# Opening products on four feature tiles in 512-column pieces, and queries and keys with both parts of x in one operand

## The diff under test

The DMA queue now brings the first 512 columns of x in one transfer, then four pieces of 128 rows x 512 columns of weights, then the rest of x and the second block (the lower 512 rows of the same columns). The first two blocks are thus halves of the depth k for all 512 query columns. For each k the four feature tiles' high weights meet both parts of x as one moving operand of 512 columns, so the output of a feature tile is a bank with two halves; the low weights are added to the second half. The keys use the same form. A bank pair holds two feature tiles. Instead of one scaling read, ScalarE copies the first half to SBUF, VectorE adds the second half, and VectorE scales the sum in SBUF. The two short spins of TensorE between the first products are gone.

```diff
--- before.py
+++ after.py
@@ -348,7 +348,7 @@
 def x_ready(K, s, c, n):
 
     if s == 0:
-        return K.dma("x1" if n else "xb")
+        return K.dma("x1" if n else "xa")
     if s in (1, 5):
         return K.empty(("pa" if s == 1 else "po", 512 * n, c))
     if s == 3:
...
@@ -409,27 +409,15 @@
         for w in due(*events):
             pe.wait_ge(*w)
 
-    def part_of(j, k):
-
-        return (0, k // 2) if j == 0 else (1, k // 4) if j == 1 else j
-
     def stand_high(out, j, hi, cols, xT, ks, ready, first):
         for k in ks:
-            await_(K.at("w_hi", part_of(j, k)), ready(k))
+            await_(K.at("w_hi", j), ready(k))
             mm(out, hi[:, k, cols], xT[0][:, k, :], first and k == ks[0], False)
             mm(out, hi[:, k, cols], xT[1][:, k, :], False, False)
 
...
     def stand_low(out, j, lo, cols, xT, ks, last):
         for k in ks:
-            await_(K.at("w_lo", part_of(j, k)))
+            await_(K.at("w_lo", j))
             t = mm(out, lo[:, k, cols], xT[0][:, k, :], False, last and k == ks[-1])
         return t
 
@@ -462,47 +450,55 @@
         lo = V.lo[:, j % NS, 0:kt * n].rearrange("p (k n) -> p k n", k=kt)
         return j, hi, lo
 
-    def gemm_a(name, w, c0, n, xT, ready, hook=None, after=None, fill=None):
-
-        kt = xT[0].shape[1]
-        for f in range(0, n, 256):
-            m = min(256, n - f)
-            j, hi, lo = block(w[:, c0 + f:c0 + f + m], kt, m)
-            tile = name + (f,)
...
+    def qk_products(w, ready, after):
+
+        for f in (512, 768):
+            j, hi, lo = block(w[:, f:f + 256], 8, 256)
+            tile = ("qk", f)
+            take(tile, *misc_pair())
+            b = K.pair(tile, 512)
+            for i in range(2):
+                cols = slice(128 * i, 128 * i + 128)
+                for k in range(8):
+                    await_(K.at("w_hi", j), ready(k))
+                    mm(b[:, i, :], hi[:, k, cols], V.hT2[:, k, :], k == 0, False)
+                await_(K.at("w_lo", j))
+                for k in range(8):
+                    t = mm(b[:, i, T:2 * T], lo[:, k, cols], hT[0][:, k, :], False, k == 7)
+                if i == 0:
+                    yield
             t.then_inc(*K.filled(tile))
             K.value["w_used", j] = K.full(tile)
-            if after:
-                after(f)
+            after(f)
             yield
+
+    def first_blocks(w, after):
+
+        outs = []
+        for f in (0, 256):
+            take(("qk", f), *misc_pair())
+            outs += [(K.pair(("qk", f), 512)[:, i, :], slice(f + 128 * i, f + 128 * i + 128)) for i in range(2)]
+        for half in range(2):
+            j, hi, lo = block(w[512 * half:512 * half + 512, 0:512], 4, 512)
+            for k in range(4):
+                there = 4 * half + k
+                await_(K.at("w_hi", (j, k // 2 if j else k)), K.at("h0_hi", there), K.empty(("n0", there)))
+                for out, cols in outs:
+                    mm(out, hi[:, k, cols], V.hT2[:, there, :], there == 0, False)
+            if half == 0:
+                norm_rest(0)
+            for k in range(4):
+                await_(K.at("w_lo", (j, k // 2 if j else k)))
+                for n, (out, cols) in enumerate(outs):
+                    t = mm(out[:, T:2 * T], lo[:, k, cols], hT[0][:, 4 * half + k, :], False, half == 1 and k == 3)
+                    if half and k == 3 and n % 2:
+                        t.then_inc(*K.filled(("qk", 256 * (n // 2))))
+            if half == 0:
+                t.then_inc(*K.up("w_used", j))
+            else:
+                K.value["w_used", j] = K.full(("qk", 256))
+        for f in (0, 256):
+            after(f)
 
     def gemm_up(name, w, c0, n, ready, hook=None):
 
@@ -581,9 +577,9 @@
         if s == 0:
 
             for k in (2 * k2, 2 * k2 + 1):
-                b = take(("n0", k), (k + 4) % 8)
+                b = take(("n0", k), (1, 2, 3, 0)[k % 4])
                 for c in range(2):
-                    for w in due(K.at("ident"), K.dma("xa") if k < 2 else x_ready(K, 0, c, k // 4)):
+                    for w in due(K.at("ident"), x_ready(K, 0, c, k // 4)):
                         pe.wait_ge(*w)
                     t = tr(b[:, c * 128:c * 128 + 128], x[:, c, k * 128:k * 128 + 128])
                 t.then_inc(*K.filled(("n0", k)))
@@ -740,9 +736,8 @@
     def after_qk(f):
         count["qk"] += 1
 
-    g = gemm_a(("qk",), W, 0, 1024, hT, h_ready(0), lambda: norm_rest(0), after_qk, lambda: spin(2))
-    for _ in range(4):
-        next(g)
+    first_blocks(W, after_qk)
+    g = qk_products(W, h_ready(0), after_qk)
 
     def low_rank():
 
@@ -751,7 +746,7 @@
         if not K.counted:
             K.blocks.append((W[:, 3072:3088], 8, 16))
         hi, lo = [a[:, j % NS, 0:1024].rearrange("p (k n) -> p k n", k=8) for a in (V.hi, V.lo)]
-        b = take(("glr", 0), misc())
+        b = take(("glr", 0), 1)
         weights_stand(b[:, 0:256], j, hi, lo, slice(0, 128), hT, range(8), h_ready(0), True, True).then_inc(
             *K.filled(("glr", 0)))
         K.value["w_used", j] = K.full(("glr", 0))
@@ -1507,19 +1502,16 @@
         dve.wait_ge(*w)
     def first_low(i):
 
-        h = (slice(0, 512), slice(512, 1024), slice(1024, 2048))[i]
-        for w in due(K.at("w_hi", (0, i) if i < 2 else 0)):
-            dve.wait_ge(*w)
-        tt(V.lo[:, 0, h], V.raw[:, 0, h], V.hi[:, 0, h].bitcast(F32), ALU.subtract).then_inc(
-            *K.up("w_lo", (0, i) if i < 2 else 0))
-        if i == 2:
-            K.value["w_lo", (0, 2)] = K.value["w_lo", (0, 3)] = K.at("w_lo", 0)
+        h = slice(512 * i, 512 * i + 512)
+        for w in due(K.at("w_hi", (0, i))):
+            dve.wait_ge(*w)
+        tt(V.lo[:, 0, h], V.raw[:, 0, h], V.hi[:, 0, h].bitcast(F32), ALU.subtract).then_inc(*K.up("w_lo_first", i))
+        K.value["w_lo", (0, i)] = K.value["w_lo", 0] = K.at("w_lo_first", i)
 
     norm_early(0)
-    first_low(0)
-    first_low(1)
+    for i in range(4):
+        first_low(i)
     norm_rest(0)
-    first_low(2)
     for i, h in enumerate((slice(0, 1024), slice(1024, 2048))):
         for w in due(K.at("w_hi", (1, i))):
             dve.wait_ge(*w)
@@ -1538,15 +1530,20 @@
     def ev_qk(f):
         if f == 0:
             diagonals(0)
+        tiles = {0: [], 256: [0, 256]}.get(f, [f])
+        for f2 in tiles:
+            tile, out = ("qk", f2), M[:, 2 * f2:2 * f2 + 512].rearrange("p (i t) -> p i t", i=2)
+            for w in due(K.at("qk_high", f2)):
+                dve.wait_ge(*w)
+            tt(out, out, K.pair(tile, 512)[:, :, T:2 * T], ALU.add).then_inc(*K.emptied(tile))
         if f == 256:
             early()
             rows_scale(0)
-        for f2 in {0: [], 256: [0, 256]}.get(f, [f]):
-            tile = ("qk", f2)
-            for w in due(K.full(tile), *rb(0)):
+        for f2 in tiles:
+            out = M[:, 2 * f2:2 * f2 + 512]
+            for w in due(K.empty(("qk", f2)), *rb(0)):
                 dve.wait_ge(*w)
-            stt(M[:, 2 * f2:2 * f2 + 512], K.bank(tile), 128 ** -0.5 if f2 < 512 else 1.0, RB[:, :], ALU.mult,
-                ALU.mult).then_inc(*K.emptied(tile))
+            stt(out, out, 128 ** -0.5 if f2 < 512 else 1.0, RB[:, :], ALU.mult, ALU.mult).then_inc(*K.up("qk_scaled", f2))
         count["qk"] += 1
 
     def ev_glr(f):
@@ -1614,7 +1611,7 @@
         yield
         while count["qk"] < 4:
             yield
-        for w in due(K.at("ebl"), *[K.empty(("qk", f)) for f in range(0, 1024, 256)]):
+        for w in due(K.at("ebl"), K.at("qk_scaled", 768)):
             dve.wait_ge(*w)
         tt(qt, qt, V.qT, ALU.mult).then_inc(*K.up("qt"))
         yield
@@ -2398,6 +2395,12 @@
     squares(0, *all_x(K, 0))
 
     def ev_qk(f):
+        for f2 in {0: [], 256: [0, 256]}.get(f, [f]):
+            tile = ("qk", f2)
+            for w in due(K.full(tile), *([K.empty(("g", 0))] if f2 == 0 else [])):
+                act.wait_ge(*w)
+            copy(M[:, 2 * f2:2 * f2 + 512].rearrange("p (i t) -> p i t", i=2), K.pair(tile, 512)[:, :, 0:T]).then_inc(
+                *K.up("qk_high", f2))
         count["qk"] += 1
 
     g = gemm_a(1024, ev_qk)
@@ -2909,7 +2912,7 @@
 
     for i in range(4):
         h = slice(512 * i, 512 * i + 512)
-        for w in due(K.dma("w0" if i >= 2 else "w_first%d" % i)):
+        for w in due(K.dma("w0" if i == 3 else "w_first%d" % i)):
             pool.wait_ge(*w)
         pool.tensor_copy(V.hi[:, 0, h], V.raw[:, 0, h]).then_inc(*K.up("w_hi_p", i))
         K.value["w_hi", (0, i)] = K.at("w_hi_p", i)
@@ -3091,17 +3094,17 @@
     xd = A["x"].rearrange("a (c p) d -> p (a c) d", p=128)
     def first(name, j, k):
 
-        src = K.blocks[j][0] if K.blocks else A["a_w_in"][0][:, 256 * j:256 * j + 256]
-        load(name, j, V.raw[:, j, :].rearrange("p (k n) -> p k n", k=8)[:, k, :],
+        src = A["a_w_in"][0][512 * j:512 * j + 512, 0:512]
+        load(name, j, V.raw[:, j, :].rearrange("p (k n) -> p k n", k=4)[:, k, :],
```

(14 more changed lines are left out.)

## The program it belongs to

```python
def rmsnorm(x, g):
    xf = x.astype(jnp.float32)
    y = xf * lax.rsqrt(jnp.mean(xf * xf, axis=-1, keepdims=True) + EPS) * g.astype(jnp.float32)
    return y.astype(x.dtype)
...
def gla_mixer(h, w_in, w_gk2, b_gk, g_onorm, w_out):
    ...
    proj = h @ w_in
    q, k, v, gate, glr = jnp.split(
        proj, [GLA_KEY_DIM, 2 * GLA_KEY_DIM, 2 * GLA_KEY_DIM + GLA_VAL_DIM,
               2 * GLA_KEY_DIM + 2 * GLA_VAL_DIM], axis=-1)
    gk = jax.nn.log_sigmoid((glr @ w_gk2 + b_gk).astype(f32)) / GLA_GATE_NORM
    ...
    qf = heads(q, GLA_HK) * (GLA_HK ** -0.5)
    kf = heads(k, GLA_HK)
    ...
    q_t = qf * jnp.exp(bcum)
    k_t = kf * jnp.exp(-bcum)
```

## Baseline

| | |
|---|---|
| time, median of 3 | 968.16 us (968.03 to 968.57) |
| the profiled execution's own time | 968.76 us |
| its span in the profile | 967.0 us |
| PE (TensorE matmul) busy | 957.4 us, 99% |
| DVE (VectorE) busy | 663.9 us, 69% |
| ACT (ScalarE) busy | 496.7 us, 51% |
| POOL (GpSimd) busy | 61.4 us, 6% |
| PE's share of the chain that ended last | 97% |
| PE / DVE / ACT busy in 0 to 10 us | 7.56 / 3.22 / 3.23 us |
| PE / DVE / ACT busy in 30 to 40 us | 10.00 / 6.69 / 5.51 us |
| PE / DVE / ACT busy in 40 to 50 us | 10.00 / 9.93 / 6.44 us |

### One profiled run, no edit

One profiled execution on the slowest core, in us unless ns is written; L12 is line 12 of the kernel. 1 busy time (PEld: TensorE's weight loads), 2 busy tenths in 40 slices (PEclk: granted clock), 3 DMA queues, 4 the chain that ended last, 5 costly groups with the idle time before them and its releaser, 6 DMA issues.

```text
span 967.0 us, 12911 instructions
## 1 busy us (share of the span) xinstructions
PE 957.4 (99%) x5270; PEld 822.5 (85%) x5270; DVE 663.9 (69%) x944; ACT 496.7 (51%) x603; POOL 61.4 (6%) x131
## 2 busy tenths in 40 slices
PE   8999999999999999999999999999999999999997
PEld 8888888888889888888888888988888888888886
DVE  5877776555578977656666698677776765666665
ACT  5555554444448855544444464555554544444454
POOL 2441000000001001000000032000000000000000
PEclk9999999999999999999999999999999999999999
DMA  8664667677462235767765566553265465555551
GB/s 260 205 198 134 208 175 232 215 195 240 174 216 89 100 125 191 221 199 214 199 212 205 187 167 196 168 177 131 80 237 195 155 215 178 202 186 186 188 193 55
DMA packets 115251, 176.57 MB, mean 183 GB/s; under 512 B 5548, under 2 KB 78200, under 8 KB 115192
## 3 DMA queue, kind: packets, MB, share of 16 engines
q1 hardware_dynamic: 115016, 175.54, 56.2%
q10 hardware_dynamic: 176, 0.20, 0.1%
HBM read 174.03 MB, written 1.70 MB: 182 GB/s over the span
## 4 chain that ended last, share of the span: by engine, by line
PE 97%; DVE 1%; DMA 1%; ACT 0%; issue 0%; SPq 0%; POOL 0%; DVEq 0%; ACTq 0%
PE ps L397 94%; PE ps L401 3%; DMA raw<-in_a_w_in 1%; DVE M L1267 0%; DVE M L1275 0%; ACT M L2214 0%; SPq L3063 0%; DVE cc L1752 0%; DVE wlo L1267 0%; ACT M L2217 0%; POOL whi L2914 0%; DVE M L2194 0%; DVE cc L1751 0%; DVE x L1267 0%; DVE cc L1267 0%
## 5 line engine op out<-in xcount | busy, mean ns | idle before, releaser
L397 PE MATMUL ps<-whi,RR 128*128 128x512 f32 (+1 forms) x1556 | 397.5, 387 | 0.0
L1267 DVE TENSOR_TENSOR wlo<-raw,whi 128x1024 fp32r<-128x1024 f32 (+1 forms) x323 | 373.3, 1198 | 16.8 <-ACT whi L2217 16.1
L2217 ACT ACTIVATE whi<-raw 128x2048 fp32r<-128x2048 f32 (+1 forms) x161 | 301.3, 1873 | 145.0 <-PE ps L397 128.8
L397 PEld LDWEIGHTS ps<-whi,RR 128*128 128x128 f32 x1556 | 283.8, 188 | 55.3 <-issue 0.7
L397 PE MATMUL ps<-RR,whi 128*128 128x512 f32 (+1 forms) x1168 | 259.8, 365 | 0.9 <-POOL whi L2914 0.9
L397 PE MATMUL ps<-wlo,RR 128*128 128x512 f32 (+1 forms) x778 | 220.5, 385 | 0.0
L397 PEld LDWEIGHTS ps<-RR,whi 128*128 128x128 f32 x1168 | 193.9, 189 | 30.7 <-issue 1.3
L397 PEld LDWEIGHTS ps<-wlo,RR 128*128 128x128 f32 x778 | 144.2, 188 | 29.5 <-DVE wlo L1267 0.2
L1267 DVE TENSOR_TENSOR M<-M,ps 128x512 f32<-128x512 f32 (+1 forms) x63 | 42.9, 683 | 179.3 <-ACT M L2217 175.0
L397 PEld LDWEIGHTS ps<-RR,wlo 128*128 128x128 f32 x1016 | 139.1, 190 | 10.1 <-DVE wlo L1267 0.7
L397 PE MATMUL ps<-RR,wlo 128*128 128x256 f32 x1016 | 144.6, 282 | 0.0
(11 more groups left out here) (115 smaller groups left out, 424.6 us busy)
## 6 DMA issues: line engine op xcount, KB each, us to landing
raw<-in_w_up SPq DMA_DIRECT2D x32, 1024.0 KB, 6.2
raw<-in_w_down SPq DMA_DIRECT2D x32, 1024.0 KB, 5.4
raw<-in_w_ff SPq DMA_DIRECT2D x32, 1024.0 KB, 5.3
raw<-in_w_in SPq DMA_DIRECT2D x23, 1024.0 KB, 5.0
raw<-in_a_w_in SPq DMA_DIRECT2D x10, 1024.0 KB, 5.3
raw<-in_a_w_out SPq DMA_DIRECT2D x4, 1024.0 KB, 5.1
raw<-in_b_w_q SPq DMA_DIRECT2D x4, 1024.0 KB, 5.5
raw<-in_b_w_out SPq DMA_DIRECT2D x4, 1024.0 KB, 5.1
```

The costliest lines, as they stand in the source:

```text
L397: return pe.matmul(out, lhsT, rhs, start=start, stop=stop, skip_group_check=True)
L1267: return dve.tensor_tensor(out, a, b, op)
L2217: return act.activation(out, in_, ACT.Copy, **k)
```

## A guess before measuring

The prediction took TensorE to bound the kernel, its own saving vanishing in a wait for VectorE's longer chain. Its terms, 3.2 - 0.5 - 0.3 = 2.4 us slower, led to 970.5 us, range 967.0 to 972.5.

## Measured

New time over old: 1.0022, so close to no change.

The changed kernel takes 970.17 us (median of 14 executions, 969.89 to 971.81) against 968.20 us before (967.96 to 969.10): ratio 1.0022, 95% interval 1.0015 to 1.0029. It is slower by 2.0 us. The prediction said 970.5 us.

The account below looks back on a forecast made before the run.

Parts of the forecast that it names:

- this copy and its place: Last keys' ScalarE copy (0.59 us) stands behind the gates' logarithm, for whose end VectorE waited only 1.19 us before the change.
- What bounds the kernel: TensorE bounds the kernel, also where the change acts; from the ninth microsecond it hardly stops.
- its own saving of 0.8 us: TensorE's 512-column products on eight query and key tiles save 0.10 us each, 0.8 us, which vanishes in the wait.
- The longer chain, 3.2 us: VectorE's chain grows by copy and addition (third pair) and copy, addition, scaling (fourth): 0.59 + 0.68 + 0.59 + 0.68 + 0.68.
- The slack, 0.5 us: Low parts of the value weights were ready at 50.00 us and taken by TensorE at 50.48 us: 0.5 us slack.
- The earlier beginning, 0.3 us: Earlier start gives VectorE's chain perhaps 0.3 us back, since the third pair still waits for VectorE's row scale.
- the sum, 2.4 us: Longer chain less slack less earlier beginning: 3.2 - 0.5 - 0.3 = 2.4 us slower; slower was given 0.55.
- the 0.2% up to which the prediction called it no change: Whole kernel's time staying within 0.2% of before, given chance 0.30.
- The bank wait: Fourth pair probably reuses the third's banks and waits for its addition, inside the same loss, no size added.
- The strongest other way: VectorE's chain begins 2 us or more earlier, low parts in time, TensorE keeps 0.8 us: 966.5 us; faster given 0.15.

## Looking back

### Why the prediction was right

The main cause of the 2.0 us is one ScalarE instruction in the wrong place. With the 512-column operand the last keys' sum is finished only after ScalarE has copied one half out of PSUM, and in ScalarE's order that copy stands behind the gates' exponential, a table load and the logarithm. VectorE idled 3.38 us for it, began the next step of the gates' chain at 41.54 us instead of 39.84 us, and made the low parts of the value weights late, for which TensorE then waited 1.7 us. The prediction named this copy and its place. With that one copy given to VectorE, and nothing else altered, the kernel took 968.42 us instead of 970.17 us, level with the 968.2 us before, although VectorE had one more instruction. That is 1.75 us of what the new form of the keys costs; with the keys put back to their old form and only the new beginning kept, the kernel took 967.32 us. The other 1.1 us fit the copy and addition of the third pair, but no run took these away alone.

Point by point:

- *What bounds the kernel.* The prediction held that TensorE hardly stops from the ninth microsecond on, so that a wait put in front of it is lost, and that its own saving of 0.8 us vanishes in that wait. This held: TensorE was busy 0.9 us less after the change (0.61 us of it the filling spins) and the span was 1.4 us longer. What is lost by the third block's low parts stays lost: from their use at 50.48 and 51.73 us to TensorE's last products the two traces take 910.16 and 910.25 us.
- *The longer chain, 3.2 us.* The prediction added copy and addition for the third pair and copy, addition and scaling for the fourth. From the first read of the third pair to the subtraction after the logarithm the trace has 39.84 - 31.25 = 8.59 us before and 41.54 - 29.77 = 11.77 us after: 3.18 us more. Of this, 1.36 us lie at the third pair (from its first read to VectorE's next step of the gates, 0.60 us before and 1.96 us after; 0.59 + 0.68 us forecast) and 1.82 us between the gates' exponential and the subtraction (0.59 + 0.68 + 0.68 us forecast).
- *The slack, 0.5 us.* Before, the third value block's low parts were ready 0.48 us ahead of their use; after, TensorE takes them 0.05 us after they are ready. Used up, as forecast. The prediction didn't look at the second block, where 1.52 us of the 1.7 us of waiting lie (slack 0.97 us before); the sum is not changed by it, since the third block has the smaller slack.
- *The earlier beginning, 0.3 us.* This term was mis-sized. The prediction held the third pair back by VectorE's row scale, but the read of the third pair began 1.48 us earlier (31.25 to 29.77 us). TensorE started the low-rank projection 1.60 us earlier: the 0.93 us wait for a weight piece and the 0.61 us of filling spins (7.58 to 8.19 us before) are gone, and its products go a little faster, while the first product comes 0.19 us later (6.54 to 6.73 us). VectorE's work after the row scale did hold TensorE up at the gates, but by 0.20 us only. With 1.48 us the sum is 3.18 - 0.43 - 1.48 = 1.27 us, and TensorE's use of the low parts came 1.25 us later (50.48 to 51.73 us).
- *Why the forecast was close all the same.* The medians differ by 2.0 us, the two profiled executions by 1.4 us. The profiled execution of before, on which both sums rest, was 0.56 us slower than the median of its kernel. Its end is like that of the others: from the third block's low parts to TensorE's last products all six traces take 910.1 to 910.4 us. Its beginning is late: it reached the low-rank projection at 20.77 us, another kernel with the same beginning at 20.32 us (four with the new beginning at 18.93 to 19.24 us). So the 1.48 us most likely show the beginning's gain too large by about half a microsecond, though no median execution was traced. By the medians of the kernels with one half of the change each, the beginning gains 0.9 us (0.3 forecast) and the keys cost 2.5 us (3.2 - 0.5 = 2.7 forecast): the keys' part was right, the beginning's too small, and in the sum, 2.4 us, that error is 0.6 us. The two halves make 1.6 us, and that both together measured 2.0 us, nearer to the 2.4 us forecast, is within the scatter of the executions and no merit of the sum. The change is only just clear of the 0.2% up to which the prediction called it no change: 0.22%, interval 0.15 to 0.29%.
- *The bank wait.* The prediction expected the fourth pair to wait for the third pair's addition, inside the same loss. TensorE waited 0.63 us there; with banks of its own for the fourth pair the kernel took 970.76 us (969.80 to 971.60), no faster, and the wait moved to the low parts (2.22 us instead of 1.52 us).
- *The strongest other way, an early start that keeps the low parts in time.* It did not come about: it wanted 2 us or more at the start, and the low parts came late. Part of it is true, though: with the new beginning alone, the keys put back to 256-column products and one read, the low parts came in time and the kernel took 967.32 us, 0.9 us faster than before (ratio 0.9987, 0.9977 to 0.9996). With the old beginning and the new keys it took 970.70 us, 2.5 us slower than before. So the change is a gain and a larger loss, and the prediction was wrong to price the first so low.

The Trainium skill says, in "PSUM — Partial Sum Buffer", section "Engine vs sequencer instructions", that the queues of ScalarE and VectorE are strict FIFO. This trace agrees: the keys' last products were over by about 37.0 us (35.89 + 1.11) and ScalarE's copy of them began at 39.60 us, at the end of the logarithm. The Trainium skill also gives about 1283 ns for a table load, in "ScalarE: Activation LUTs", section "What ACT_TABLE_LOAD costs"; the load that stood between the two functions took 1.28 us here.

### What to carry to other kernels

A read of PSUM split over two engines ties the second to the program order of the first: before moving half of an evacuation to another engine, look what stands ahead of it there, and what stands behind the waiting engine's instruction. Here the product form saved TensorE 5.84 - 5.70 = 0.14 us on the fourth pair, and the extra read cost 1.75 us because of its place. Total busy time would have said the opposite: of the two kernels that differ in who makes that copy, the one with more work on VectorE, the fuller engine there, is the quicker.

### What the runs showed that was not expected

The beginning with four feature tiles in 512-column pieces was worth more than the prediction gave it: TensorE reached the low-rank projection at 19.17 us instead of 20.77 us, although the first product needs twice as many columns of x. Before, the first four transposes of x ran at 4.55 us, the next four after a wait at 6.13 us, and spins and a wait of 0.93 us for a weight piece stood between the first products. Now all eight transposes run from 5.02 us on, and from 6.73 us on the products of the first four depth tiles ran as one group, with one wait, at its start. The kernel before, then the changed one:

```profile
7.58 0.61 PE L397 MATMUL ps<-ones 128*128 128x128 f32 x4
...
20.77 2.08 PE L397 MATMUL ps<-RR,whi 128*128 128x256 f32 x16
```

```profile
5.02 1.10 PE L401 MATMUL ps<-ident,x 128*128 128x128 f32 x8 [0.41 <-DMA x<-in_x]
...
6.73 3.92 PE L397 MATMUL ps<-RR,whi 128*128 128x512 f32 x16 [0.61 <-ACT RR L2214]
...
19.17 2.08 PE L397 MATMUL ps<-RR,whi 128*128 128x256 f32 x16
```

The granted clock, a mean over the span, was 0.999 of full speed (the 2.4 GHz level) without the filling spins too, as before.
